# Encoder layer on one core: the pooled product of the mixer goes behind the fourth up tile of its step

## The chip, the cores and the metric

One core of a Trainium2 chip runs the whole kernel. The metric is the device time of one execution in microseconds (us). Engines are named PE (TensorE matmuls), PEld (its weight loads), DVE (VectorE), ACT (ScalarE), POOL (GpSimd) and SP (SyncE, which issues most DMAs).

## The reference, cut to what matters

One layer (DEPTH = 1) on 2560 rows of width 1024: a pooling mixer, then a squared-ReLU MLP, with RMSNorm ahead of each and at the end.

```python
def pool_mixer(h, w, scale):              # windows 2, 4, 8, 16, one for each 256 columns
    ...
        mean = (jnp.take(csg, hi, axis=1) - jnp.take(csg, lo, axis=1)) / cnt
        outs.append(mean - hf[:, :, sl])
    d = jnp.stack(outs, axis=2).astype(h.dtype)
    y = jnp.einsum('bsgc,gce->bsge', d, w).reshape(B, S, D)
    return y * scale

def sqrelu_mlp(h, w_up, w_down):
    a = jax.nn.relu(jnp.einsum('bsd,df->bsf', h, w_up))
    return jnp.einsum('bsf,fd->bsd', a * a, w_down)

        x = x + y
        x = x + sqrelu_mlp(rms_norm(x, norm_mlp_g[i]), w_up[i], w_down[i])
    return rms_norm(x, final_norm_g)
```

## The kernel before, in words

The rows come in 5 groups of 512. A group takes 8 steps, so there are 40 steps; a step covers 512 of the 4096 columns of the MLP. Every fp32 operand is split into a high part (a cast by ACT) and a low part (a subtraction by DVE), and each product is made of three matmuls (high by high, high by low, low by high).

In a step PE computes four **up tiles** (`up_tile`, lines L1169 to L1171, 24 matmuls of 512 columns each, into `up_ps`) for step n, and seven **products** (`product`, L1188 to L1190, 12 matmuls of 512 columns each) for the step before: the down projection is done as a seven-product scheme with the products P1, P5, P6, P3, P4, P7, P2 in this order. The sixth product is P7, the seventh P2.

The products go into a ring in PSUM, `ring_ps`, of two pairs of banks. Every user of the ring has a turn, counted by `TURN`; a product with turn r may start when turn r-2 has been read (`pe.wait_ge(ring_read, r - 1)`), and DVE reads it by `evict` (L832, adding it to `m_acc`). DVE works through its list strictly in the order written, and so does ACT.

The mixer of group g+1 is computed during group g (g = 0 to 3), one window in each of the steps 3, 4, 5 and 6 of the group, which are called **window steps** here; there are 16 of them. In a window step PE transposes normed rows (`turn_window`, L1198; `turn_halos`, L1205), ACT copies them out, POOL forms the window sums, and then:

- `subtract_own` (DVE, L887) subtracts the row itself; `split_pooled` makes the high part `dt_hi` (ACT, L573) and the low part `dt_lo` (DVE, L892);
- `pool_out` (PE, L1213 to L1215) is the **pooled product**: two halves of 12 matmuls of 256 columns each. Both halves take turns in the same ring, between P7 and P2, and PE has to see `dt_lo_done` first;
- `add_pooled` (DVE, L875) reads the two halves from the ring and adds them to `xr`.

So the seventh product P2 may start only when the first half has been read by `add_pooled`, and the first product of the next step only when the second half has been.

Around them DVE also does `split_wu` (L756, low part of an up weight tile, behind ACT's cast L496, which itself stands behind `activate`, L533 and L535, on the up tile that was finished), `sum_a` (L809 and others, sums of the activations), and `split_a` (L773). In group 0 alone the down weights are made: `sum_w` (L785, L789, L793, L797) and `split_w` (L765 on DVE behind L513 on ACT), from `wd_raw`, which SP loads (L362); the parts are stored to `w_cache`, and the later groups load them from there.

Of the kernel before, what the change touches and what calls it, by code (L numbers as in the profile page):

```python
# [104 lines left out]
def weight_slot(q):  # L105

    return q % W_SLOTS if q < CACHED else (3, 4, 2, 0, 1)[(q - CACHED) % (W_SLOTS + W_MORE)]


def slot_before(q):  # L110

    if q < CACHED:
        return q - W_SLOTS if q >= W_SLOTS else None
    return q - W_SLOTS - W_MORE if q >= CACHED + W_MORE else None


def build(nc, x, halos, w_up, w_down, pool_w, pool_scale, g_mix, g_mlp, g_fin, ends, bands, ident_in,
# [8 lines left out]
    with ctx:  # L126
# [128 lines left out]
        def ring_pair(r):  # L255
            return ring_ps[:, 2 * (r % 2):2 * (r % 2) + 2, :]
# [78 lines left out]
        def stores_of_slot(q):  # L335

            return sum(1 for p in range(min(q, CACHED)) if weight_slot(p) == weight_slot(q))
# [143 lines left out]
        def _(act):  # L481
# [17 lines left out]
            def split_w(q):  # L499

                if not 0 <= q < CACHED:
                    return
                n, k = q // NP, q % NP
                if k in (P5, P6, P4):
                    act.wait_ge(t_done, 4 * n + {P5: 1, P6: 3, P4: 4}[k])
                elif k == P7:
                    act.wait_ge(t_done, 4 * n + 2)
                else:
                    act.wait_ge(raw_in[0 if k == P1 else 1], 16 * (n + 1))
                if q >= W_SLOTS:  # L510
                    act.wait_ge(ring_full, TURN[slot_before(q)] + 1)
                    act.wait_ge(w_stored[weight_slot(q)], 16 * stores_of_slot(q))
                nc.scalar.copy(w_operand(q)[:, 0, :, :], w_source(q)).then_inc(w_hi_done, 1)  # L513

            def split_a(q):

                if not 0 <= q < PRODUCTS:
                    return
                n, k = q // NP, q % NP
                if k in S_PLACE:  # L520
                    act.wait_ge(s_done, 4 * n + S_PLACE[k])
                act.wait_ge(sq_done, FP * n + (2 if k == P1 else FP))
                if q >= A_SLOTS:
                    act.wait_ge(ring_full, TURN[q - A_SLOTS] + 1)
                nc.scalar.copy(a_slot[:, q % A_SLOTS, 0, :, :], a_source(q)).then_inc(a_hi_done, 1)  # L525
# [45 lines left out]
            def split_pooled(m, w):  # L571
                act.wait_ge(diff_done, WINDOWS * (m - 1) + w + 1)
                nc.scalar.copy(dt_hi[:, :, :], sums[w % 2][:, :, HALO:HALO + GT]).then_inc(dt_hi_done, 1)  # L573
# [36 lines left out]
            for i in ACT_TILES:  # L610
                act.wait_ge(first_in[i], 16)
                n = ROW_N[i]
# [23 lines left out]
            for i in (4, 2):  # L636
                act.wait_ge(first_rs_done, TILE_ORDER.index(i) + 1)
                n = ROW_N[i]
# [26 lines left out]
            def step(n):  # L665
                q0 = NP * (n - 1)
                g, s = n // PAIRS, n % PAIRS
                mixes, w = g < LAST, s - WINDOW_STEP
                windows = mixes and 0 <= w < WINDOWS
                if windows:  # L670
                    keep_turned(g + 1, w)
                activate(4 * n)
                split_wu(4 * n + 2)
                split_a(q0 + 2)
                split_w(q0 + 3)
                split_a(q0 + 3)
                split_w(q0 + 4)
                if windows:
                    keep_turned_halos(g + 1, w)
                if mixes and s == MIXED_STEP:  # L680
                    mixed_stats(g + 1)
                activate(4 * n + 1)
                split_wu(4 * n + 3)
                split_a(q0 + 4)
                split_w(q0 + 5)
                split_a(q0 + 5)
                split_w(q0 + 6)
                if mixes and s == STATS_STEP:
                    row_stats(g + 1)
                if windows:  # L690
                    split_pooled(g + 1, w)
                if mixes and s == MIXED_STEP:
                    norm_mixed(g + 1)
                activate(4 * n + 2)
                split_wu(4 * n + 4)
                split_a(q0 + 6)
                split_w(q0 + 7)
                split_a(q0 + 7)
                split_w(q0 + 8)
                if mixes and 0 <= s - STATS_STEP < WINDOWS:  # L700
                    norm_rows(g + 1, s - STATS_STEP)
                activate(4 * n + 3)
                split_wu(4 * n + 5)
                split_a(q0 + 8)
                split_w(q0 + 9)
# [45 lines left out]
        def _(dve):  # L751
# [117 lines left out]
            def add_pooled(m, w):  # L869
                c = slice(w * WC, (w + 1) * WC)  # L870
                for half in range(2):
                    r = TURN[(m, w, half)]
                    rows = xr[:, 2 * half:2 * half + 2, c]
                    dve.wait_ge(ring_full, r + 1)
                    nc.vector.tensor_tensor(rows, ring_pair(r)[:, :, 0:WC], rows, ALU.add).then_inc(ring_read, 1)  # L875
# [8 lines left out]
            def subtract_own(m, w):  # L884
                dve.wait_ge(summed, SUM_STEPS[WINDOWS] * (m - 1) + SUM_STEPS[w + 1])
                s = sums[w % 2][:, :, HALO:HALO + GT]
                nc.vector.scalar_tensor_tensor(s, s, 0.5 ** (w + 1), ht[:, :, HALO:HALO + GT],  # L887
                                               ALU.mult, ALU.subtract).then_inc(diff_done, 1)

            def split_pooled(m, w):  # L890
                dve.wait_ge(dt_hi_done, WINDOWS * (m - 1) + w + 1)
                nc.vector.tensor_tensor(dt_lo[:, :, :], sums[w % 2][:, :, HALO:HALO + GT],  # L892
                                        dt_hi[:, :, :].bitcast(f32), ALU.subtract).then_inc(dt_lo_done, 1)
# [72 lines left out]
            def step(n):  # L966
                q0 = NP * (n - 1)
                g, s = n // PAIRS, n % PAIRS
                w = s - WINDOW_STEP
                windows = g < LAST and 0 <= w < WINDOWS  # L970
                split_wu(4 * n + 2)
                if n > 0:
                    evict(q0 + P1)
                    split_a(q0 + P6)
                    sum_a(n - 1, P3)
                    split_w(q0 + P3)
                    evict(q0 + P5)
                    split_a(q0 + P3)
                    sum_a(n - 1, P7)
                    split_w(q0 + P4)  # L980
                split_wu(4 * n + 3)
                if n > 0:
                    evict(q0 + P6)
                    split_a(q0 + P4)
                    split_w(q0 + P7)
                    evict(q0 + P3)
                    split_a(q0 + P7)
                    split_w(q0 + P2)
                if windows:
                    subtract_own(g + 1, w)  # L990
                    split_pooled(g + 1, w)
                split_wu(4 * n + 4)
                if n > 0:
                    evict(q0 + P4)
                    split_a(q0 + P2)
                    evict(q0 + P7)
                sum_w(n, P5)
                split_w(q0 + NP + P1)
                split_a(q0 + NP + P1)
                if windows:  # L1000
                    add_pooled(g + 1, w)
                split_w(q0 + NP + P5)
                sum_w(n, P7)
                sum_w(n, P6)
                split_wu(4 * n + 5)
                sum_a(n, P5)
                if n > 0:
                    evict(q0 + P2)
                split_a(q0 + NP + P5)
                if not is_boundary(n + 1):  # L1010
                    sum_a(n, P6)
                    split_w(q0 + NP + P6)
                    sum_w(n, P4)
# [147 lines left out]
        def _(pe):  # L1161
# [88 lines left out]
            for i in TILE_ORDER:  # L1250
                n = ROW_N[i]
# [40 lines left out]
            def step(n):  # L1292
                q0 = NP * (n - 1)
                g, w = n // PAIRS, n % PAIRS - WINDOW_STEP
                windows = g < LAST and 0 <= w < WINDOWS
                if windows:
                    turn_window(g + 1, w)
                up_tile(4 * n)
                product(q0 + 0)
                product(q0 + 1)  # L1300
                if windows:
                    turn_halos(g + 1, w)
                up_tile(4 * n + 1)
                product(q0 + 2)
                product(q0 + 3)
                up_tile(4 * n + 2)
                product(q0 + 4)
                product(q0 + 5)
                if windows:
                    pool_out(g + 1, w)  # L1310
                up_tile(4 * n + 3)
                product(q0 + 6)

            def boundary(n):
# [99 lines left out]
```

## Time and profile before

| | |
|---|---|
| median of 3 runs | 1790.71 us (1789.93 to 1791.59) |
| profiled execution, its own time | 1790.22 us |
| its span, first to last instruction | 1788.4 us |
| PE busy | 1756.3 us, 98% |
| DVE busy | 1122.7 us, 63% |
| ACT busy | 761.4 us, 43% |
| POOL busy | 158.7 us, 9% |
| mean granted clock of TensorE | 0.996 |

The span is what the trace covers; the execution's own time is 1.8 us longer. Busy time of PE is modelled for a pipeline, so 98% says that PE is hardly ever without a matmul, not that it runs at its peak. A row of a timeline gives the start, the length, the engine, the line, the operation, output and inputs, and in brackets how long the engine was idle before it and whom it waited for. The start of one row to the start of the next is what an instruction takes up in a run of several, a little less than its length.

### The profile page before, as it was taken

Reading aid. Unit: us, or ns where it says so; the run is one execution under the profiler, and the core shown is the slowest. Engines: PE = TensorE matmul, PEld = TensorE weight load, DVE = VectorE, ACT = ScalarE, POOL = GpSimd, SP = SyncE. Lnnn points to the kernel's source line nnn. Section 1 sums busy time; section 2 is a strip of 40 time slices with the busy share of each in tenths; the row PEclk is TensorE's granted clock in tenths of the full one; section 3 lists DMA queues with packets and bytes.
Section 4 is the critical chain, followed back from the end, with each engine's and each line's share of the span. In section 5 each row is a group of like instructions: output and inputs, shape, how many; then the busy total and the mean of one; then the engine's idle time right before and its main releaser. Section 6 shows DMA issues by size and latency. Waiting matters only on the chain.

```text
span 1788.4 us, 20968 instructions
## 1 busy us (share of the span) xinstructions
PE 1756.3 (98%) x8156; PEld 1461.8 (82%) x8156; DVE 1122.7 (63%) x1178; ACT 761.4 (43%) x1186; POOL 158.7 (9%) x139
## 2 busy tenths in 40 slices
PE   8999999999999999999999999999999999999996
PEld 8888887778888888888888888888888888888885
DVE  6678888786555564765555647645556575445447
ACT  6556554554343335344333344343333543233232
POOL 4000112001001120010011200000112010000001
PEclk9999999999999999999999999999999999999998
DMA  7597766668856665668666555776665657666654
GB/s 266 218 348 281 265 252 242 245 263 326 307 212 224 223 224 212 247 242 295 243 223 223 213 212 204 280 295 223 224 224 212 235 205 273 240 223 239 233 202 163
DMA packets 80902, 432.67 MB, mean 242 GB/s; under 512 B 8860, under 2 KB 10780, under 8 KB 42916
## 3 DMA queue, kind: packets, MB, share of 16 engines
q1 hardware_dynamic: 57764, 347.44, 52.6%
q10 hardware_dynamic: 23040, 83.90, 13.8%
q8 instruction: 65, 1.06, 0.2%
q14 instruction: 33, 0.27, 0.0%
HBM read 360.00 MB, written 71.30 MB: 241 GB/s over the span
## 4 chain that ended last, share of the span: by engine, by line
PE 89%; DVE 6%; ACT 1%; DMA 1%; issue 1%; POOL 1%; ACTq 0%; SPq 0%; POOLq 0%; DVEq 0%
PE up_ps L1169 16%; PE up_ps L1171 16%; PE up_ps L1170 16%; PE ring_ps L1188 13%; PE ring_ps L1190 13%; PE ring_ps L1189 13%; DVE m_acc L832 1%; PE ring_ps L1213 1%; DVE w_slot L765 1%; PE ring_ps L1215 1%; PE ring_ps L1214 1%; DVE a_slot L773 1%; PE mix_ps L1198 1%; DVE wu_lo L756 1%; DMA wd_raw<-w_down 1%
## 5 line engine op out<-in xcount | busy, mean ns | idle before, releaser
L756 DVE TENSOR_TENSOR wu_lo<-wu_raw,wu_hi 128x1024 fp32r<-128x1024 f32 x158 | 195.8, 1239 | 579.7 <-ACT wu_hi L496 579.7
L1169 PE MATMUL up_ps<-h_hi,wu_hi 128*128 128x512 f32 x1280 | 501.4, 392 | 0.6 <-DVE h_lo L897 0.6
L1171 PE MATMUL up_ps<-h_hi,wu_lo 128*128 128x512 f32 x1280 | 498.5, 389 | 0.0
L1170 PE MATMUL up_ps<-h_lo,wu_hi 128*128 128x512 f32 x1280 | 498.5, 389 | 0.0
L533 ACT ACTIVATE a_raw<-up_ps 128x512 f32<-128x512 f32 x160 | 95.3, 596 | 509.0 <-PE up_ps L1171 509.0
L832 DVE TENSOR_TENSOR m_acc<-ring_ps,m_acc 128x1024 f32<-128x1024 f32 x245 | 298.6, 1219 | 18.8 <-PE ring_ps L1190 18.4
L1188 PE MATMUL ring_ps<-w_slot,a_slot 128*128 128x512 f32 x760 | 296.8, 391 | 1.1 <-DVE m_acc L832 1.1
L1190 PE MATMUL ring_ps<-w_slot,a_slot 128*128 128x512 f32 x760 | 295.9, 389 | 0.0
L1189 PE MATMUL ring_ps<-w_slot,a_slot 128*128 128x512 f32 x760 | 295.7, 389 | 0.0
L1171 PEld LDWEIGHTS up_ps<-h_hi,wu_lo 128*128 128x128 f32 x1280 | 240.2, 188 | 50.5
L1169 PEld LDWEIGHTS up_ps<-h_hi,wu_hi 128*128 128x128 f32 x1280 | 240.3, 188 | 49.4 <-DVE h_lo L897 1.2
L1170 PEld LDWEIGHTS up_ps<-h_lo,wu_hi 128*128 128x128 f32 x1280 | 240.4, 188 | 48.3
L525 ACT CAST a_slot<-s_sum 128x512 fp32r<-128x512 f32 x160 | 99.4, 621 | 278.4 <-PE ring_ps L1190 98.5
L1188 PEld LDWEIGHTS ring_ps<-w_slot,a_slot 128*128 128x128 f32 x760 | 142.6, 188 | 31.1 <-issue 1.5
L1190 PEld LDWEIGHTS ring_ps<-w_slot,a_slot 128*128 128x128 f32 x760 | 142.6, 188 | 29.9
L1189 PEld LDWEIGHTS ring_ps<-w_slot,a_slot 128*128 128x128 f32 x760 | 142.7, 188 | 29.2
L496 ACT CAST wu_hi<-wu_raw 128x1024 fp32r<-128x1024 f32 x160 | 165.4, 1034 | 0.0
L1188 PE MATMUL ring_ps<-w_more,a_slot 128*128 128x512 f32 x360 | 140.6, 391 | 0.1
L1190 PE MATMUL ring_ps<-w_more,a_slot 128*128 128x512 f32 x360 | 140.2, 389 | 0.0
L1189 PE MATMUL ring_ps<-w_more,a_slot 128*128 128x512 f32 x360 | 140.1, 389 | 0.0
L773 DVE TENSOR_TENSOR a_slot<-s_sum,a_slot 128x512 fp32r<-128x512 f32 x160 | 134.1, 838 | 3.4 <-ACT a_slot L525 3.4
L525 ACT CAST a_slot<-a_raw 128x512 fp32r<-128x512 f32 x120 | 74.5, 621 | 104.6 <-PE ring_ps L1190 104.5
(136 smaller groups left out, 1642.2 us busy)
## 6 DMA issues: line engine op xcount, KB each, us to landing
w_slot<-w_cache SPq DMA_DIRECT2D x134, 1024.0 KB, 5.1
w_more<-w_cache SPq DMA_DIRECT2D x90, 1024.0 KB, 5.1
wu_raw<-w_up ACTq DMA_DIRECT2D x160, 512.0 KB, 3.2
w_cache<-w_slot SPq DMA_DIRECT2D x56, 1024.0 KB, 4.9
wd_raw<-w_down SPq DMA_DIRECT2D x16, 1024.0 KB, 8.7
xr<-x SPq DMA_DIRECT2D x20, 512.0 KB, 7.6
out<-m_acc SPq DMA_DIRECT2D x20, 512.0 KB, 5.6
pw_slot<-pw_cache SPq DMA_DIRECT2D x16, 512.0 KB, 4.3
```

Source lines behind the costliest of these rows:

```text
L496: nc.scalar.copy(wu_hi[:, u % FT, :, :], wu_raw[:, u % FT, :, :]).then_inc(wu_hi_done, 1)
L525: nc.scalar.copy(a_slot[:, q % A_SLOTS, 0, :, :], a_source(q)).then_inc(a_hi_done, 1)
L533: nc.scalar.activation(a, up_ps[:, u % FT, :], ACT.Relu).then_inc(relu_done, 1)
L756: nc.vector.tensor_tensor(wu_lo[:, u % FT, :, :], wu_raw[:, u % FT, :, :], wu_hi[:, u % FT, :, :].bitcast(f32), ALU.subtract).then_inc(wu_ ...
L773: nc.vector.tensor_tensor(a_slot[:, i, 1, :, :], a_source(q), a_slot[:, i, 0, :, :].bitcast(f32), ALU.subtract).then_inc(a_lo_done, 1)
L832: nc.vector.tensor_tensor(dst, src, dst, ALU.add).then_inc(ring_read, 1)
L1169: nc.tensor.matmul(o, hi, h2_hi[:, d, :], start=(d == 0), stop=False)
L1170: nc.tensor.matmul(o, hi, h2_lo[:, d, :], start=False, stop=False)
L1171: last = nc.tensor.matmul(o, lo, h2_hi[:, d, :], start=False, stop=(d == DT - 1))
L1188: nc.tensor.matmul(dst, a_hi, hi, start=(k == 0), stop=False)
L1189: nc.tensor.matmul(dst, a_hi, lo, start=False, stop=False)
L1190: last = nc.tensor.matmul(dst, a_lo, hi, start=False, stop=(k == 1))
```

## The change

The instructions are the same; their place in three lists changes, in the 16 window steps alone. On PE the pooled product moves from ahead of the fourth up tile of the step to behind it, so that it stands directly ahead of the product P2. On DVE `subtract_own` and `split_pooled` move from ahead of `split_wu(4n+4)` and the eviction of P4 to behind the eviction of P7, and `add_pooled` moves from behind the first `split_a` of the next step to just ahead of the eviction of P2. On ACT `split_pooled` moves from ahead of `activate(4n+2)` to behind the cast of the same `split_a`. The turns in the ring stay as they were: P4, P7, first half, second half, P2.

```diff
--- before, ACT, step(n)
+++ after
                 split_w(q0 + 6)
                 if mixes and s == STATS_STEP:
                     row_stats(g + 1)
-                if windows:
-                    split_pooled(g + 1, w)
                 if mixes and s == MIXED_STEP:
                     norm_mixed(g + 1)
                 activate(4 * n + 2)
...
                 split_a(q0 + 6)
                 split_w(q0 + 7)
                 split_a(q0 + 7)
+                if windows:
+                    split_pooled(g + 1, w)
                 split_w(q0 + 8)
--- before, DVE, step(n)
+++ after
                     evict(q0 + P3)
                     split_a(q0 + P7)
                     split_w(q0 + P2)
-                if windows:
-                    subtract_own(g + 1, w)
-                    split_pooled(g + 1, w)
                 split_wu(4 * n + 4)
                 if n > 0:
                     evict(q0 + P4)
                     split_a(q0 + P2)
                     evict(q0 + P7)
+                if windows:
+                    subtract_own(g + 1, w)
+                    split_pooled(g + 1, w)
                 sum_w(n, P5)
                 split_w(q0 + NP + P1)
                 split_a(q0 + NP + P1)
-                if windows:
-                    add_pooled(g + 1, w)
                 split_w(q0 + NP + P5)
                 sum_w(n, P7)
                 sum_w(n, P6)
                 split_wu(4 * n + 5)
                 sum_a(n, P5)
+                if windows:
+                    add_pooled(g + 1, w)
                 if n > 0:
                     evict(q0 + P2)
                 split_a(q0 + NP + P5)
--- before, PE, step(n)
+++ after
                 product(q0 + 4)
                 product(q0 + 5)
+                up_tile(4 * n + 3)
                 if windows:
                     pool_out(g + 1, w)
-                up_tile(4 * n + 3)
                 product(q0 + 6)
```

What stands in DVE's list in a window step of group 0, from the eviction of P7 (the first L832) to the eviction of P2 (the last), before:

```order
L832 TENSOR_TENSOR m_acc<-ring_ps,m_acc 128x1024
L785 TENSOR_TENSOR t_sum<-wd_raw 128x1024
L765 TENSOR_TENSOR w_slot<-wd_raw,w_slot 128x1024
L773 TENSOR_TENSOR a_slot<-a_raw,a_slot 128x512
L875 TENSOR_TENSOR xr<-ring_ps,xr 128x2x256 x2
L765 TENSOR_TENSOR w_slot<-t_sum,w_slot 128x1024
L789 TENSOR_TENSOR wd_raw<-wd_raw 128x2x512
L793 TENSOR_TENSOR t_sum<-wd_raw,t_sum 128x1024
L756 TENSOR_TENSOR wu_lo<-wu_raw,wu_hi 128x1024
L809 TENSOR_TENSOR s_sum<-a_raw 128x512
L832 TENSOR_TENSOR m_acc<-ring_ps,m_acc 128x1024
```

The same stretch after the change:

```order
L832 TENSOR_TENSOR m_acc<-ring_ps,m_acc 128x1024
L887 SCALAR_TENSOR_TENSOR sums<-sums,ht 128x2x512
L892 TENSOR_TENSOR dt_lo<-sums,dt_hi 128x1024
L785 TENSOR_TENSOR t_sum<-wd_raw 128x1024
L765 TENSOR_TENSOR w_slot<-wd_raw,w_slot 128x1024
L773 TENSOR_TENSOR a_slot<-a_raw,a_slot 128x512
L765 TENSOR_TENSOR w_slot<-t_sum,w_slot 128x1024
L789 TENSOR_TENSOR wd_raw<-wd_raw 128x2x512
L793 TENSOR_TENSOR t_sum<-wd_raw,t_sum 128x1024
L756 TENSOR_TENSOR wu_lo<-wu_raw,wu_hi 128x1024
L809 TENSOR_TENSOR s_sum<-a_raw 128x512
L875 TENSOR_TENSOR xr<-ring_ps,xr 128x2x256 x2
```

The pair L887 and L892 has come in behind P7's eviction, and the two additions of the pooled halves, L875, which had three instructions between themselves and that eviction, now have ten.

The same stretch in a window step of groups 1 to 3, where no down weights are made, before:

```order
L832 TENSOR_TENSOR m_acc<-ring_ps,m_acc 128x1024
L773 TENSOR_TENSOR a_slot<-a_raw,a_slot 128x512
L875 TENSOR_TENSOR xr<-ring_ps,xr 128x2x256 x2
L756 TENSOR_TENSOR wu_lo<-wu_raw,wu_hi 128x1024
L809 TENSOR_TENSOR s_sum<-a_raw 128x512
L832 TENSOR_TENSOR m_acc<-ring_ps,m_acc 128x1024
```

And after the change:

```order
L832 TENSOR_TENSOR m_acc<-ring_ps,m_acc 128x1024
L887 SCALAR_TENSOR_TENSOR sums<-sums,ht 128x2x512
L892 TENSOR_TENSOR dt_lo<-sums,dt_hi 128x1024
L773 TENSOR_TENSOR a_slot<-a_raw,a_slot 128x512
L756 TENSOR_TENSOR wu_lo<-wu_raw,wu_hi 128x1024
L809 TENSOR_TENSOR s_sum<-a_raw 128x512
L875 TENSOR_TENSOR xr<-ring_ps,xr 128x2x256 x2
```

Here L875 has passed L756 and L809, which both stand behind the end of the fourth up tile.

## Rows read from the trace of the kernel before

**Rows 1.** The page: span, and PE's busy time, share, instructions

```profile
span 1788.4 us, 20968 instructions
PE 1756.3 (98%) x8156; PEld 1461.8 (82%) x8156; DVE 1122.7 (63%) x1178; ACT 761.4 (43%) x1186; POOL 158.7 (9%) x139
```

**Rows 2.** Waits of PE: total us, times, longest

```profile
PE ring_ps L1213 <- DVE m_acc L832: 5.7, 2, 4.0
PE mix_ps L1239 <- DVE h_lo L897: 4.4, 5, 1.9
```

**Rows 3.** Timeline, PE, group 0, window steps 5 and 6

```profile
271.21 0.36 PE L1213 MATMUL ring_ps<-pw_slot,dt_hi 128*128 128x256 f32 x1 [1.74 <-DVE m_acc L832]
...
274.38 0.40 PE L1169 MATMUL up_ps<-h_hi,wu_hi 128*128 128x512 f32 x1
...
313.65 0.39 PE L1188 MATMUL ring_ps<-w_slot,a_slot 128*128 128x512 f32 x1
...
320.49 0.52 PE L1213 MATMUL ring_ps<-pw_slot,dt_hi 128*128 128x256 f32 x1 [3.96 <-DVE m_acc L832]
...
324.95 0.40 PE L1169 MATMUL up_ps<-h_hi,wu_hi 128*128 128x512 f32 x1
```

**Rows 4.** Timeline, DVE, group 0, window step 6

```profile
319.13 1.22 DVE L832 TENSOR_TENSOR m_acc<-ring_ps,m_acc 128x1024 f32<-128x1024 f32 x1
```

**Rows 5.** Timeline, PE, group 1, window step 3

```profile
540.19 0.28 PE L1213 MATMUL ring_ps<-pw_slot,dt_hi 128*128 128x256 f32 x1
...
543.20 0.40 PE L1169 MATMUL up_ps<-h_hi,wu_hi 128*128 128x512 f32 x1
...
548.69 0.39 PE L1188 MATMUL ring_ps<-w_more,a_slot 128*128 128x512 f32 x1
...
551.41 0.81 PE L1198 MATMUL mix_ps<-ident,xw 128*128 128x128 f32 x6
```

**Rows 6.** Timeline, DVE, group 1, window step 3

```profile
540.39 1.22 DVE L832 TENSOR_TENSOR m_acc<-ring_ps,m_acc 128x1024 f32<-128x1024 f32 x1 [0.25 <-PE ring_ps L1190]
541.53 0.68 DVE L773 TENSOR_TENSOR a_slot<-a_raw,a_slot 128x512 fp32r<-128x512 f32 x1
...
551.12 1.23 DVE L756 TENSOR_TENSOR wu_lo<-wu_raw,wu_hi 128x1024 fp32r<-128x1024 f32 x1 [7.03 <-ACT wu_hi L496]
...
552.86 1.22 DVE L832 TENSOR_TENSOR m_acc<-ring_ps,m_acc 128x1024 f32<-128x1024 f32 x1
```

**Rows 7.** Timeline, ACT, group 1, window step 3

```profile
548.89 0.60 ACT L533 ACTIVATE a_raw<-up_ps 128x512 f32<-128x512 f32 x1 [5.81 <-PE up_ps L1171]
```

**Rows 8.** Timeline, DVE, group 0, window step 4

```profile
217.22 1.21 DVE L887 SCALAR_TENSOR_TENSOR sums<-sums,ht 128x1024 f32<-128x1024 f32 x1
219.55 1.23 DVE L892 TENSOR_TENSOR dt_lo<-sums,dt_hi 128x1024 fp32r<-128x1024 f32 x1 [1.12 <-ACT dt_hi L573]
...
225.66 1.21 DVE L785 TENSOR_TENSOR t_sum<-wd_raw 128x1024 f32<-128x1024 f32 x1
...
228.53 1.28 DVE L875 TENSOR_TENSOR xr<-ring_ps,xr 128x512 f32<-128x512 f32 x2
229.73 1.21 DVE L765 TENSOR_TENSOR w_slot<-t_sum,w_slot 128x1024 fp32r<-128x1024 f32 x1
...
232.18 1.23 DVE L793 TENSOR_TENSOR t_sum<-wd_raw,t_sum 128x1024 f32<-128x1024 f32 x1
```

**Rows 9.** Timeline, ACT, group 0, window step 6

```profile
319.47 1.05 ACT L513 CAST w_slot<-wd_raw 128x1024 fp32r<-128x1024 f32 x1 [0.99 <-DMA wd_raw<-w_down]
320.42 0.61 ACT L525 CAST a_slot<-a_raw 128x512 fp32r<-128x512 f32 x1
```

**Rows 10.** Line L362, the loads of wd_raw in group 0

```profile
DMA to landing us min/median/max: 4.8/8.7/12.0
```

**Rows 11.** Stretches: us, busy time by engine, granted clock, DMA share, GB/s

```profile
320.00:322.00 2.00, 1.51 (x7) 1.54 (x8) 2.00 (x4) 1.03 (x2) 0.00 (x0) 0.63 0.98 412
377.00:381.00 4.00, 2.06 (x13) 1.36 (x12) 3.51 (x6) 2.50 (x5) 0.00 (x0) 1.00 0.13 52
```

## The prediction

> **What bounds the kernel now.** I read the page first: PE is busy in 1756.3 of 1788.4 us [rows 1], so there is little idle time to win, and any new wait of PE is paid in full. The waits of PE come second: in the whole execution the pooled product waits twice for DVE, 5.7 us in all, the longest wait 4.0 us [rows 2]. The timeline of PE then shows where: both are in group 0, 1.74 us in window step 5 and 3.96 us in window step 6 [rows 3]. The row that releases the second is the eviction of P4, L832 [rows 4]; DVE does it behind L887 and L892, where it stands in line. In a window step of group 1 there is no such wait: the pooled product, the fourth up tile and P2 follow each other without a gap, 3.01 us, 5.49 us and 2.72 us [rows 5]. So the change can win at most what group 0 lost.
>
> **What the change removes.** The pooled product no longer needs the eviction of P4 at that place. That saves 1.74 + 3.96 = 5.70 us [rows 3]. Behind the 3.96 us the 24 pooled matmuls took 324.95 - 320.49 = 4.46 us, against 274.38 - 271.21 = 3.17 us in step 5 [rows 3]: the granted clock in that stretch was 0.63 of full, on its way between the levels of 2.4 and 1.2 GHz [rows 11]. Those 1.29 us go too. Gain: **7.0 us**.
>
> **What it puts on the path, groups 1 to 3.** The ring is not changed: P2 may start when DVE has read the first pooled half. Before, a whole up tile lay between the pooled product and P2, and L875 stood close behind P7's eviction. Now P2 follows the pooled product directly, and L875 stands behind L756 and L809. Let E be the end of the fourth up tile, 548.69 us in the row [rows 5]. ACT takes the tile up 0.20 us later [rows 7]; L756, which needs ACT's activation and cast of the next weight tile, starts at 551.12, E + 2.43; with L809 it takes 1.74 us, and what stands next starts at 552.86, E + 4.17 [rows 6]. After the change that is L875. Two halves take 1.28 us and 1.20 in line [rows 8], so one is done after 0.68; and from DVE's end to PE's start 0.14 us pass (319.13 + 1.22 = 320.35, PE at 320.49; [rows 3, 4]). So PE sees the first half read at E + 4.99. It has finished both halves at E + 3.01 [rows 5]. It waits 1.98 us, in each of 4 window steps of 3 groups: 12 x 1.98 = **+23.8 us**. Nothing hides this: the two halves are the only work between the up tile and P2.
>
> Could ACT's part slip further? ACT was idle for 5.81 us before it took the tile up [rows 7], and into that hole goes one cast, `dt_hi`, of about 1 us (L892 waits 1.12 us for it, [rows 8]). `dt_lo` itself is in time: P7's eviction starts at 540.39, 0.20 us behind the end T of P7 (540.19, [rows 5, 6]); the next instruction follows after 1.14 us (541.53), so L887 starts at T + 1.34, L892 2.33 us later [rows 8], and it is seen by PE at T + 3.67 + 1.23 + 0.14 = T + 5.04, ahead of the up tile's end at T + 5.49.
>
> **The same in group 0.** There the chain on DVE is longer, since the list between P7's eviction and L875 holds the making of the down weights. L892 starts at T + 3.67 as above and takes 1.14 in line, as the eviction of the same size does [rows 6], so L785 starts at T + 4.81. From L785 to L793 the row of before takes 232.18 - 225.66 = 6.52 us, of which L875 twice is 229.73 - 228.53 = 1.20; without it 5.32 [rows 8]. L793 starts at T + 10.13 and takes 1.14 in line, L756 and L809 behind it 1.74 [rows 6] (L756's cast is there by then, 2.43 us behind the up tile, T + 7.9). So L875 starts at T + 13.01 and PE sees its first half at T + 13.83. PE would be ready at T + 5.44 + 3.17 = T + 8.61 (an up tile is two products of 2.72 us; [rows 3, 5]). It waits 5.22 us, in window steps 3, 4 and 5.
>
> In step 6 something is later still. ACT's `dt_hi` now stands behind the cast of `wd_raw`, and that waited for the load until 319.47 [rows 9]. P7 ends at 313.65 + 2.72 = 316.37 = T [rows 3, 5]. The casts at 319.47 and 320.42 take 0.95 and about 0.53 in line, so `dt_hi` starts at 320.95, is done at 322.0, and L892 starts at T + 5.68, 2.01 us later than above. The pooled product then waits for `dt_lo` until T + 7.05 instead of starting at T + 5.44: 1.61 us, a wait that was not there. P2 waits from T + 7.05 + 3.17 = T + 10.22 until T + 13.83 + 2.01 = T + 15.84: 5.62 us. Together 7.23 us. Group 0: 3 x 5.22 + 7.23 = **+22.9 us**.
>
> **The clock.** After PE had stood idle for 3.96 us the granted clock fell [rows 3, 11]; it stayed at 1.00 in the stretch that holds the longest wait of the other kind, 1.9 us [rows 2, 11]. Four of the new waits are longer than 5 us, so I charge each with the 1.29 us that the one row shows: **+5.2 us**, with 0 as the lower bound. I charge the 12 short ones with nothing, and keep 1.29 us for each as the upper bound. The Trainium skill (TensorE: Matmul & The Clock Gate, Part 1: The HAM clock gate) says that the half rate is the default state and that activity releases it, and that the length of the slow stretch varies from run to run. By that rule alone the short waits could be charged as well; the row of the 1.9 us wait speaks against it.
>
> **Bounds and what costs nothing.** The load of `wd_raw` took from 4.8 to 12.0 us, 8.7 in the middle [rows 10]. With 4.8 the extra 2.0 us of step 6 vanish; with 12.0 the cast of `dt_hi` would be late in all four steps of group 0, by about 1.5, 1.7, 3.4 and 3.7 us more: +10 us. DVE does no more work than before, and its idle time (7.03 us before L756 alone, [rows 6]) is used up in part, which costs nothing. On SP the load of the next pooled weight waits for the second pooled half, which now ends later; behind it in SP's list stand a store that waits for DVE's later work and a load that waits for P2, which comes behind the pooled product anyway, so nothing is held up. POOL's window sums start in the first half of the step, as before.
>
> **Sum.** 23.8 + 22.9 + 5.2 - 7.0 = +44.9 us. The profiled execution took 1790.2 us (span 1788.4), so its like would take 1835.1; the median of the runs is 0.5 us above it: **1835.6 us**, slower by 2.5%.
>
> **Rivals.**
> - *The additions are in time* (faster). If the first half were read by E + 3.01, P2 would not wait, and the 7.0 us would be left: 1783.7 us. For it speaks that before no wait for L875 is in the list of waits. It decides at L875's start: by E + 2.2. Against it stands that L756, ahead of it in the list, started at E + 2.43 before [rows 6]. Chance 0.03.
> - *The load of wd_raw holds dt_hi in every step of group 0*: +10 us, 1845 us. For it: the 0.99 us wait in step 6 [rows 9] and loads of up to 12.0 us [rows 10]. Chance 0.10.
> - *The clock falls in the short waits too*, by the skill's rule: 12 x 1.29 = +15.5 us, 1851 us. Chance 0.05.
> - *The change does little*: the new waits come only where DVE is loaded most, or cancel the gain; between 1787 and 1794 us. It needs P2 in groups 1 to 3 to find its half read, and group 0 to lose no more than 7 us. Chance 0.02.
> - My forecast, with 0 to 6.4 us for the clock and a load within some 2 us of the middle: 1827 to 1842 us. Chance 0.80.
>
> **How the numbers follow.** The likeliest case gives 1835.6. Its low end is that less 5.2 for the clock, 2.0 for step 6 and 12 x 0.08 for halves that are released after their 0.60 in line: 1827. The range goes on to the late loads: 1826 to 1847 us. A measurement of this kernel tells about 0.2% (3.6 us) from no change. Slower 0.95, the same 0.02, faster 0.03.
>
> **What would show it.** In the waits of PE a new line, L1188 waiting for L875, some 16 times, with about 2 us in groups 1 to 3 and over 5 us in group 0, about 45 us in all; the line of L1213 waiting for L832 gone; L1213 waiting for L892 once, in group 0's step 6. The granted clock below 1.00 behind the long waits alone. The prediction is wrong if P2 starts with no gap behind the pooled product in groups 1 to 3, since then L875 runs ahead of where I put it, or if the pooled product waits for `dt_lo` in the later groups, since then L887 and L892 are later than worked out.

## Result: slower by 3.1%, as forecast in kind, with more lost to the clock

The changed kernel takes 1846.34 us (median of 5 runs, 1845.66 to 1849.2) against 1790.71 us (5 runs): ratio 1.0314, 95% interval 1.03 to 1.0329. That is 55.6 us more; the forecast was 44.9 more, and its range, 1826 to 1847 us, holds the time just under its upper end. The profiled execution took 1849.2 us, the longest of the five, so its trace holds some 3 us more than the median. Of the executions behind the times below, one of the kernel with the PE part alone took 3606 us, with matmuls of 0.68 us in place of 0.39 at a granted clock of 1.00, and is left out of its median; why is open.

The page of the changed kernel, span and engines, answers to [rows 1]: PE has 73.7 us in which it isn't busy, where it had 32.1.

```profile
span 1847.4 us, 20968 instructions
PE 1773.7 (96%) x8156; PEld 1474.7 (80%) x8156; DVE 1122.9 (61%) x1178; ACT 761.0 (41%) x1186; POOL 158.8 (9%) x139
```

DVE did the same work, 1122.9 us against 1122.7. The waits of PE, answering to [rows 2], in us in total, times, longest:

```profile
PE ring_ps L1188 <- DVE xr L875: 45.5, 16, 5.8
PE mix_ps L1239 <- DVE h_lo L897: 4.0, 4, 3.3
...
PE ring_ps L1213 <- DVE dt_lo L892: 1.5, 1, 1.5
```

The line that the change was aimed at, L1213 waiting for L832, is gone with its 5.7 us. In its place P2 waits for the additions of the pooled halves, once in every window step.

The timeline of the changed kernel in group 1, window step 3, first PE, then DVE, then ACT, answers to [rows 5 to 7]. The fourth up tile ends at 571.98, where the first L1213 starts.

```profile
571.98 0.28 PE L1213 MATMUL ring_ps<-pw_slot,dt_hi 128*128 128x256 f32 x1
...
576.99 0.47 PE L1188 MATMUL ring_ps<-w_more,a_slot 128*128 128x512 f32 x1 [1.97 <-DVE xr L875]
579.80 0.38 PE L1198 MATMUL mix_ps<-ident,xw 128*128 128x128 f32 x2
```

```profile
570.22 1.23 DVE L892 TENSOR_TENSOR dt_lo<-sums,dt_hi 128x1024 fp32r<-128x1024 f32 x1 [1.12 <-ACT dt_hi L573]
...
574.41 1.22 DVE L756 TENSOR_TENSOR wu_lo<-wu_raw,wu_hi 128x1024 fp32r<-128x1024 f32 x1 [2.37 <-ACT wu_hi L496]
575.55 0.69 DVE L809 TENSOR_TENSOR s_sum<-a_raw 128x512 f32<-128x512 f32 x1
576.16 1.28 DVE L875 TENSOR_TENSOR xr<-ring_ps,xr 128x512 f32<-128x512 f32 x2
```

```profile
569.13 1.05 ACT L573 CAST dt_hi<-sums 128x1024 fp32r<-128x1024 f32 x1 [1.71 <-DVE sums L887]
570.09 1.71 ACT L553 ACTIVATE xw<-xr,rs_x 128x256 f32<-128x256 f32 x4
571.70 0.49 ACT L553 ACTIVATE xw<-xh,rs_x 16x256 f32<-16x256 f32 x1
572.18 0.60 ACT L533 ACTIVATE a_raw<-up_ps 128x512 f32<-128x512 f32 x1
```

Read them from E = 571.98. DVE idles 2.37 us until ACT has cast the next up weights, does L756 from E + 2.43 and L809, and starts L875 at E + 4.18; PE goes on with P2 at E + 5.01, having waited 1.97 us with nothing to do. ACT, which had 5.81 us to spare here before [rows 7], takes the tile up with none left, at E + 0.20 as before. The cast L573 isn't all that filled its time: the scalings L553 now stand behind the cast, where they ran ahead of the idle time before:

```profile
540.97 1.71 ACT L553 ACTIVATE xw<-xr,rs_x 128x256 f32<-128x256 f32 x4
```

The same in group 0, window step 3, DVE, answering to [rows 8]; P7 ends at T = 179.72. The last row is of window step 6, where P7 ends at 337.40.

```profile
183.39 1.23 DVE L892 TENSOR_TENSOR dt_lo<-sums,dt_hi 128x1024 fp32r<-128x1024 f32 x1 [1.11 <-ACT dt_hi L573]
184.53 1.22 DVE L785 TENSOR_TENSOR t_sum<-wd_raw 128x1024 f32<-128x1024 f32 x1
...
189.86 1.23 DVE L793 TENSOR_TENSOR t_sum<-wd_raw,t_sum 128x1024 f32<-128x1024 f32 x1
...
192.74 1.28 DVE L875 TENSOR_TENSOR xr<-ring_ps,xr 128x512 f32<-128x512 f32 x2
...
343.18 1.23 DVE L892 TENSOR_TENSOR dt_lo<-sums,dt_hi 128x1024 fp32r<-128x1024 f32 x1 [3.21 <-ACT dt_hi L573]
```

PE in the same two steps, step 3 in the first three rows and step 6 in the last three:

```profile
179.72 0.39 PE L1169 MATMUL up_ps<-h_hi,wu_hi 128*128 128x512 f32 x1
...
185.16 0.28 PE L1213 MATMUL ring_ps<-pw_slot,dt_hi 128*128 128x256 f32 x1
...
193.57 0.77 PE L1188 MATMUL ring_ps<-w_slot,a_slot 128*128 128x512 f32 x1 [5.38 <-DVE xr L875]
...
337.40 0.39 PE L1169 MATMUL up_ps<-h_hi,wu_hi 128*128 128x512 f32 x1
...
344.45 0.38 PE L1213 MATMUL ring_ps<-pw_slot,dt_hi 128*128 128x256 f32 x1 [1.45 <-DVE dt_lo L892]
...
353.36 0.77 PE L1188 MATMUL ring_ps<-w_slot,a_slot 128*128 128x512 f32 x1 [5.80 <-DVE xr L875]
```

Between L892 and L875 DVE stands idle for no more than 0.1 us: in step 3 the eight instructions that stand between the two fill the time, and set the wait. In step 6 ACT's cast for L892 was late, because ACT had waited for the load of `wd_raw`:

```profile
340.63 1.05 ACT L513 CAST w_slot<-wd_raw 128x1024 fp32r<-128x1024 f32 x1 [5.07 <-DMA wd_raw<-w_down]
```

The waits are not the whole loss: behind some of them the granted clock fell, so that the matmuls took longer. Stretches of the changed kernel (columns as in [rows 11], the granted clock is the number after POOL): one behind a short wait in which it held, one behind a short wait in which it fell, two behind the long waits of steps 3 and 4 of group 0, and one behind a wait of 3.33 us at a place that the change leaves as it was (L1239, at the turn to group 1).

```profile
576.00:580.00 4.00, 3.01 (x14) 2.51 (x15) 1.44 (x4) 0.00 (x0) 0.00 (x0) 1.00 0.41 130
671.00:675.00 4.00, 3.89 (x10) 3.11 (x11) 0.56 (x1) 0.00 (x0) 0.00 (x0) 0.57 0.21 86
193.00:198.00 5.00, 4.43 (x12) 3.51 (x13) 1.02 (x2) 0.00 (x0) 0.00 (x0) 0.60 0.60 226
245.00:251.00 6.00, 5.34 (x13) 4.10 (x14) 1.11 (x2) 0.00 (x0) 0.00 (x0) 0.50 0.49 186
406.00:412.00 6.00, 6.00 (x18) 5.07 (x19) 5.96 (x8) 2.72 (x4) 0.00 (x0) 0.50 0.42 175
```

P2 takes 2.81 us in the first (576.99 to 579.80); in the second it took 4.40 us (671.11 to 675.51), though PE had waited the same 1.97 us ahead of it. Of the twelve short waits seven are like the first, with P2 at 2.81 to 2.83 us, and five like the second, with P2 at 4.40 to 4.44. What decides between the two is open.

### The profile page after: what moved, and what is told of

Its sections match the earlier page's. It is cut to its first block, busy times and chain, and to the rows that moved or that the text cites. A ratio compares the mean times of both kernels' runs of the same rounds, so it can differ in the third digit from the quotient of the medians.

```text
span 1847.4 us, 20968 instructions
## 1 busy us (share of the span) xinstructions
PE 1773.7 (96%) x8156; PEld 1474.7 (80%) x8156; DVE 1122.9 (61%) x1178; ACT 761.0 (41%) x1186; POOL 158.8 (9%) x139
## 4 chain that ended last, share of the span: by engine, by line
PE 82%; DVE 8%; ACT 3%; issue 3%; DMA 2%; POOL 1%; ACTq 0%; SPq 0%; POOLq 0%; DVEq 0%
PE up_ps L1169 14%; PE up_ps L1171 14%; PE up_ps L1170 14%; PE ring_ps L1188 13%; PE ring_ps L1190 13%; PE ring_ps L1189 13%; DVE m_acc L832 2%; DMA wd_raw<-w_down 1%; DVE w_slot L765 1%; ACT xw L553 1%; ACT wu_hi L496 1%; PE mix_ps L1198 1%; DVE sums L887 1%; DVE wu_lo L756 1%; DVE s_sum L809 1%
## 5 line engine op out<-in xcount | busy, mean ns | idle before, releaser
L756 DVE TENSOR_TENSOR wu_lo<-wu_raw,wu_hi 128x1024 fp32r<-128x1024 f32 x158 | 195.7, 1239 | 583.4 <-ACT wu_hi L496 583.4
L832 DVE TENSOR_TENSOR m_acc<-ring_ps,m_acc 128x1024 f32<-128x1024 f32 x245 | 298.7, 1219 | 76.6 <-PE ring_ps L1190 76.1
L1188 PE MATMUL ring_ps<-w_slot,a_slot 128*128 128x512 f32 x760 | 304.8, 401 | 36.8 <-DVE xr L875 35.7
L1189 PE MATMUL ring_ps<-w_slot,a_slot 128*128 128x512 f32 x760 | 302.1, 398 | 0.0
L1190 PE MATMUL ring_ps<-w_slot,a_slot 128*128 128x512 f32 x760 | 301.8, 397 | 0.0
L1188 PEld LDWEIGHTS ring_ps<-w_slot,a_slot 128*128 128x128 f32 x760 | 146.7, 193 | 69.6 <-issue 39.2
L1190 PEld LDWEIGHTS ring_ps<-w_slot,a_slot 128*128 128x128 f32 x760 | 146.5, 193 | 31.5
L1189 PEld LDWEIGHTS ring_ps<-w_slot,a_slot 128*128 128x128 f32 x760 | 146.8, 193 | 30.2
```

Of the source, the lines that this page charges most:

```text
L756: nc.vector.tensor_tensor(wu_lo[:, u % FT, :, :], wu_raw[:, u % FT, :, :], wu_hi[:, u % FT, :, :].bitcast(f32), ALU.subtract).then_inc(wu_ ...
L832: nc.vector.tensor_tensor(dst, src, dst, ALU.add).then_inc(ring_read, 1)
L1188: nc.tensor.matmul(dst, a_hi, hi, start=(k == 0), stop=False)
L1189: nc.tensor.matmul(dst, a_hi, lo, start=False, stop=False)
L1190: last = nc.tensor.matmul(dst, a_lo, hi, start=False, stop=(k == 1))
```

## Experiments

The **theory**: P2 waits because L875, the reading of the first pooled half, stands in DVE's list behind L756 and L809, and in group 0 behind the making of the down weights as well; what goes beyond the forecast is the clock. The **rivals**: that the new order on PE alone makes P2 wait, since nothing lies between it and the halves in the ring; that the late subtraction and splits have a share; that the excess is lateness on DVE or ACT.

### The PE part alone

```diff
--- kernel before, PE
                 product(q0 + 5)
+                up_tile(4 * n + 3)
                 if windows:
                     pool_out(g + 1, w)
-                up_tile(4 * n + 3)
                 product(q0 + 6)
```

> The kernel before with the change's PE part alone: the pooled product goes behind the fourth up tile, while VectorE's and ScalarE's lists stay as they were before. If the place of the additions L875 in VectorE's list is the cause, PE's new order costs nothing by itself: VectorE stands at L875 waiting when the first half is done (1.5 us behind the up tile) and PE sees it read about 2.4 us behind the up tile, ahead of the 3.0 us at which it wants P2. So no wait of L1188 for L875 in groups 1 to 3, the 5.7 us of L1213 waiting for L832 gone, 1783 to 1786 us, and less than the kernel before. If the rival holds, that a product directly behind the pooled halves in the ring waits whatever VectorE's order is, because nothing lies between them on PE, there are 16 waits of 1.5 us or more and 1815 us or more.

Measured: 1782.0 us against 1791.78, ratio 0.9945 (0.9931 to 0.9958); that is 1 us under the range. The median is that of the other four executions. The kernel was run a second time for its trace:

> The kernel before with the change's PE part alone, once more for its trace (in the profiled execution of the first time TensorE ran at half speed from end to end). If the additions' place is the cause of the loss: no wait of L1188 for L875 in groups 1 to 3, none of L1213 for L832, at most about 1 us for L875 in steps 5 and 6 of group 0; 1781 to 1784 us.

1782.85 us against 1790.60, ratio 0.9951 (0.9938 to 0.9965). In its waits of PE, L1213 waiting for L832 is gone, and P2 waits once (step 6 of group 0):

```profile
PE mix_ps L1239 <- DVE h_lo L897: 5.8, 5, 4.0
...
PE ring_ps L1188 <- DVE xr L875: 0.8, 1, 0.8
```

And the DVE timeline in group 1, window step 3:

```profile
536.69 0.68 DVE L773 TENSOR_TENSOR a_slot<-a_raw,a_slot 128x512 fp32r<-128x512 f32 x1
542.42 0.69 DVE L875 TENSOR_TENSOR xr<-ring_ps,xr 128x512 f32<-128x512 f32 x1 [5.05 <-PE ring_ps L1215]
543.86 0.69 DVE L875 TENSOR_TENSOR xr<-ring_ps,xr 128x512 f32<-128x512 f32 x1 [0.75 <-PE ring_ps L1215]
544.47 1.22 DVE L756 TENSOR_TENSOR wu_lo<-wu_raw,wu_hi 128x1024 fp32r<-128x1024 f32 x1
```

DVE stands at L875 for 5.05 us, which costs nothing here, and reads the first half as soon as it is there. The rival on PE's order falls, and this kernel, one of the change's three lists, beats both: it keeps the gain and pays 0.8 us of the waits.

### The additions put back

```diff
--- changed kernel, DVE
                 split_a(q0 + NP + P1)
+                if windows:
+                    add_pooled(g + 1, w)
                 split_w(q0 + NP + P5)
...
                 sum_a(n, P5)
-                if windows:
-                    add_pooled(g + 1, w)
```

> The changed kernel with the two additions L875 alone put back behind the first split_a of the next step; the subtraction and the splits of the pooled slice stay late. If L875's place is the cause, the waits of L1188 for L875 fall from 45.5 us to 0 in groups 1 to 3 and under 1 us a step in group 0; the wait for dt_lo in step 6 of group 0 (1.45 us) stays: 1785 to 1789 us. If the late subtraction and splits have a share in the loss, more than 1795 us, with waits of L1213 for L892 in several steps. If it is the order on PE, about 1835 us or more.

Measured: 1784.0 us against 1791.78, ratio 0.9956 (0.9944 to 0.9969); that too is 1 us under the range. Of the waits of P2 for L875 one of 0.5 us is left, in step 6 of group 0; the one for `dt_lo` is there as before:

```profile
PE mix_ps L1239 <- DVE h_lo L897: 3.5, 4, 2.9
...
PE ring_ps L1213 <- DVE dt_lo L892: 1.4, 1, 1.4
...
PE ring_ps L1188 <- DVE xr L875: 0.5, 1, 0.5
```

So some 63 us (55.6 more than the kernel before, and now 7.8 less) hang on where two instructions stand. The late subtraction and splits have no share that can be told from nothing: this kernel takes 2.0 us more than the one above, its wait for `dt_lo` is 1.4 us, and the intervals of the two overlap.

### The additions late, and nothing else

```diff
--- kernel before, DVE
                 split_a(q0 + NP + P1)
-                if windows:
-                    add_pooled(g + 1, w)
...
                 sum_a(n, P5)
+                if windows:
+                    add_pooled(g + 1, w)
```

> The kernel before, with PE's order, the subtraction and the splits as before, and the two additions L875 alone put late, directly ahead of P2's eviction. If L875's place is the cause, this is worse than the whole change: the first half is seen read 4.99 us behind the fourth up tile, as in the changed kernel, but PE is ready for P2 at that tile's end, 3.0 us earlier, so all 16 window steps wait 5.0 us: 80 us, and with 1.7 to 2 us for the clock behind each some 110 us more than before, about 1890 to 1905 us. If the order on PE is the cause, nothing changes: 1791 us.

Measured: 1903.98 us against 1791.78, ratio 1.0626 (1.061 to 1.0643). The waits of PE:

```profile
PE ring_ps L1188 <- DVE xr L875: 77.4, 16, 4.8
PE ring_ps L1213 <- DVE m_acc L832: 5.7, 2, 4.0
```

With PE's old order the wait is there too, and longer by the pooled product that no longer fills part of it. So the loss belongs to the list of DVE; PE's new order softens it.

### The additions two instructions earlier

```diff
--- changed kernel, DVE
                 sum_w(n, P6)
+                if windows:
+                    add_pooled(g + 1, w)
                 split_wu(4 * n + 5)
                 sum_a(n, P5)
-                if windows:
-                    add_pooled(g + 1, w)
```

> The changed kernel with the two additions L875 two instructions earlier, ahead of the split of the next up weights (L756) and the sum L809 instead of behind them. If the sums of the prediction hold, the 12 waits of groups 1 to 3 vanish (nothing is left there between the split_a and L875), and in group 0 each wait gets shorter by the 1.74 us of the two instructions: 5.38 to 3.6 us, with 1.45 + 4.1 us in step 6; 16 us of waits, some 4 to 8 us for the clock, less the 7 us that the change takes away: 1802 to 1810 us. If all 16 waits come from one cause on PE, 1840 us or more.

Measured: 1806.05 us against 1791.78, ratio 1.008 (1.0067 to 1.0094). The waits of PE:

```profile
PE ring_ps L1188 <- DVE xr L875: 15.0, 4, 4.1
...
PE ring_ps L1213 <- DVE dt_lo L892: 1.5, 1, 1.5
```

The twelve waits of the later groups are gone, the four of group 0 fell from 21.9 to 15.0 us, 1.73 us each, as long as the two instructions that L875 passed. The two parts of the sum, the one behind L756 and L809 and the one behind the down weights, are separate and add up.

### The wait filled

```diff
--- changed kernel, PE
                     pool_out(g + 1, w)
+                    for _ in range(54 if g == 0 else 20):
+                        nc.tensor.transpose(mix_ps[:, 1, 0:P], ident[:, :], ident[:, :])
                 product(q0 + 6)
```

> The changed kernel, in which PE fills the wait ahead of P2 with transposes of the identity into a bank that is free there (54 in group 0, 20 in groups 1 to 3, some 0.1 us each, about as long as the waits), so that it isn't idle. The chain on VectorE that P2 waits for is the same, so P2 starts no earlier; only the granted clock behind the wait can change. If the 11 us by which the changed kernel was slower than forecast are the clock (8.6 us behind the four long waits, 8.5 us behind five of the twelve short ones in the profiled run), the clock stays at 1.00 there and the time falls to about 1828 to 1834 us, near the forecast without its clock term. If they are something else, lateness on VectorE or ScalarE, the time stays at 1843 us or more.

Measured: 1832.32 us against 1789.84, ratio 1.0237 (1.0223 to 1.0251). PE does more work and the kernel is faster than the changed one: 42.5 us over its kernel before in place of 55.6. The first fence is the line of its page with the engines, where PE is busy nearly throughout. The second has a stretch with the filled wait and P2 in window step 3 of group 0 and one with P2 in window step 3 of group 1; the clock held at 1.00 in both, as it did behind all sixteen waits. The third is the start and the end of P2 in the latter:

```profile
PE 1803.0 (99%) x8612; PEld 1511.5 (83%) x8612; DVE 1122.7 (61%) x1178; ACT 761.5 (42%) x1186; POOL 158.8 (9%) x139
```

```profile
186.50:195.00 8.50, 8.50 (x68) 8.06 (x67) 5.88 (x7) 2.85 (x6) 0.00 (x0) 1.00 0.96 354
568.00:572.00 4.00, 4.00 (x23) 3.38 (x22) 1.71 (x2) 1.59 (x3) 0.00 (x0) 1.00 0.18 28
```

```profile
567.25 0.47 PE L1188 MATMUL ring_ps<-w_more,a_slot 128*128 128x512 f32 x1
...
570.09 1.03 PE L1198 MATMUL mix_ps<-ident,xw 128*128 128x128 f32 x8
```

### Only the short waits filled

The same with `range(0 if g == 0 else 20)`.

> The changed kernel with the transposes in the twelve short waits (2.0 us) of groups 1 to 3 alone; the four long waits of group 0 stay empty. It splits the 14 us that filling all sixteen took off. If the clock falls in some of the short waits too (five of twelve in the profiled run of the changed kernel, 1.7 us each), this takes off 5 to 9 us against the changed kernel: 1837 to 1841 us. If only waits as long as those of group 0 cost clock, as the prediction charged it, nothing comes off: 1846 us.

Measured: 1839.8 us against 1790.6, ratio 1.0277 (1.0263 to 1.0291), 49.2 us over its kernel before. By these differences the clock behind the twelve short waits costs 55.6 - 49.2 = 6.4 us, and that behind the four long ones 49.2 - 42.5 = 6.7 us; together 13.1 us. By the intervals of the ratios each of the three is good to some 3.6 us. The trace of the changed kernel agrees: P2 takes 1.6 us more in the five short cases in which the clock fell than in the other seven, 8.0 us, and behind the four long waits 4.45 to 5.25 us in place of the 2.82 behind a filled one, 7.8 us; that execution was 2.9 us above the median. The waits of PE show what is left empty:

```profile
PE ring_ps L1188 <- DVE xr L875: 21.9, 4, 5.8
```

## Why the prediction was right, and where it was short

- **The gain** was there: L1213 no longer waits for L832 in any trace with PE's new order, and the kernel with that part alone is 0.5% faster, 8 to 10 us against the 7.0 worked out. The traces show 1.6 us of the rest: from the end of P7 to the end of P2 a window step of groups 1 to 3 takes 11.09 us with PE's new order, where it took 11.22. Why the same matmuls take less there was not tried.
- **Groups 1 to 3**: forecast 12 waits of 1.98 us, measured 12 of 1.96 to 1.97. The chain behind the up tile came out to 0.02 us. In one place this was close: the step counted the cast of about 1 us in ACT's idle time and not the 2.1 us of L553 that came to stand behind it. In nine of the twelve steps ACT was ready only when the tile was; had it been later, each wait would have been longer.
- **Group 0, steps 3 to 5**: forecast 5.22 us, measured 5.38. DVE came out as worked out (L892 at T + 3.67, L793 at T + 10.14, L875 at T + 13.02); PE was ready 0.13 us earlier, because the pooled halves took 3.04 us and not the 3.17 of the row of step 5 that I took, [rows 3]. P2 itself started at T + 13.85, 0.02 us off.
- **Group 0, step 6**: forecast 1.61 + 5.62 us, measured 1.45 + 5.80, the same sum to 0.02 us. `dt_lo` was seen at T + 7.05, as forecast. The late load of `wd_raw` held `dt_hi` in this step alone; the rival with all four steps did not come.
- **The clock** is the term of the sum that was mis-sized. The step said: charge the four long waits with 1.29 us each, the short ones with nothing, 5.2 us. The experiments with filled waits show 6.7 us for the long ones and 6.4 for the short ones. Two things were wrong. The 1.29 us came from one wait, behind which pooled matmuls of 256 columns followed [rows 3]; behind the new waits P2 follows, and it took 4.45 to 5.25 us in place of 2.82, at a granted clock of 0.50 to 0.61. And one stretch with a wait of 1.9 us at 1.00 [rows 11] was taken as proof that such waits cost no clock. In the profiled run of the changed kernel it fell in five of twelve waits of the same length, 1.6 us each. So the sign named in the prediction, a clock below 1.00 behind the long waits alone, did not come. The rule of the Trainium skill that I set aside (TensorE: Matmul & The Clock Gate, Part 1: The HAM clock gate), that the length of the slow stretch varies from run to run, is borne out by P2 in window step 3 of group 0: it took 4.45 us in the trace of the changed kernel and 5.26 us in that of the kernel with only the short waits filled, which does the same there. The rival built on it, a fall in all twelve, was too much, and the truth lay between.
- **The turn to group 1** has no term in the sum. It is where the stretch at 1.00 of [rows 11] was taken; in the changed kernel PE waits 3.33 us there for DVE, at L1239, and the granted clock is 0.50 behind it. From the end of P2 in step 6 of group 0 to the end of P7 in step 3 of group 1 that trace takes 208.44 us, where the one before took 207.06. The longest wait of L1239 is 1.9 to 4.0 us in the traces of these kernels, and why it differs was not followed up.
- **The range** held the time in part by luck. It went up to 1847 us for late loads of `wd_raw`, +10 us, and these did not come. The forecast with its own room for the clock, 0 to 6.4 us, ended at 1842, and the time lies 4 us above that: a clock term of more than twice its size took up the room that was left for the loads.
- **What is left**: the kernel with all waits filled is 42.5 us over before, where the forecast without its clock term says 39.7. Its trace shows where most of the 2.8 us are. In window step 3 of group 1 the halves start at E = 562.24 and P2 at 567.25, E + 5.01, as in the changed kernel; but P2 takes 2.84 us there, and 2.82 behind the long waits, in place of the 2.72 of a P2 that did not wait [rows 5], which the sum took. That is 1.8 us over 16 steps, and 2.81 to 2.83 behind the unfilled short waits says that it isn't the filling. In steps 3 to 5 of group 0 the 54 transposes last longer than the wait: P2 starts 8.69 us behind the first L1213, where it was 8.41, 0.8 us in all. The remainder lies within what the runs of one kernel differ by.

## What to carry to other kernels

When a product is moved up against the next user of the same ring, ask where its reader stands in the other engine's list, and count everything ahead of it, above all what waits for the very tile that was moved out of the way. An engine that isn't the bound may stand at a wait for 5 us at no cost; the same instruction placed later, so that the engine isn't held up, cost some 63 us. Wherever the matmul engine is given a new wait, add what the clock takes behind it, worked out with the matmuls that follow there, and do not read from one wait at full clock that others of its length are free.

## What the runs showed of the hardware

Waits of TensorE of one length, 1.97 us, at the same place in a repeating step, were followed by the full clock in seven cases (granted 1.00) and by a fall to the lower level in five (0.61 or 0.62 over P2). Once down, it stayed so for most of P2. The timeline of PE in the changed kernel behind 671.11 shows one case: matmuls of 512 columns start 0.43 us apart from 671.76 to 674.75, and 0.23 us apart from 675.05. Useless transposes in the waits, which kept the engine busy and otherwise only delayed three P2s by 0.28 us, bought back 13.1 us of 55.6, give or take 3.6.
